# First step of feed-forwards 2 to 4 with x stationary, tile by tile, inside the layer norm

## What was changed

In feed-forwards f = 1, 2 and 3, step 0 has x stationary and 256 weight columns moving, so that gate and up come out with tokens in partitions, one tile at a time. The x_hi products of tile 0 (both kinds, high and low weights) stand between the transposes of tile 0 and those of tile 1; the x_hi products of tile 1 and the two x_lo parts follow. The eight warming matmuls ahead of tile 1's transposes are gone there. The up weights of step 0 are split earlier, into a ring slot of their own and over the loaded unit. Their h is turned by four TensorE transposes behind the gate product of step 1. The signals of two semaphores, s_wri and s_spare, are joined in one.

```diff
+                if f > 0 and (kind, s_) == (1, 0):
+                    units.append((k, src, (f_mm[1], NSTEP * f + 1)))
+                    units.append((0, None, (f_mm[1], NSTEP * f + 1)))
...
-        def norm_pe(pe, L):
-            for t in range(TT):
-                keep_warm(pe, WARM[t])
+        def norm_pe(pe, L, tiles=range(TT), warm=None):
+            for t in [tiles] if isinstance(tiles, int) else tiles:
+                keep_warm(pe, WARM[t] if warm is None else warm)
...
         def ffn_act(act, f):
-            split_act(act, f, 1, 0)
+            if f == 0:
+                split_act(act, f, 1, 0)
             for s_ in range(NSTEP):
                 c = NSTEP * f + s_
+                by_tile = f > 0 and s_ == 0
                 act.wait_ge(f_mm[0], c + 1)
                 if c:
                     act.wait_ge(f_h, c)
                 nc.scalar.activation(silu, up_bank(0, s_)[:].rearrange("p (a t) -> p a t", a=2),
                                      ACT.Silu).then_inc(f_silu, 1)
                 split_act(act, f, *((0, s_ + 1) if s_ < NSTEP - 1 else (2, s_)))
-                act.wait_ge(f_h, c + 1)
-                nc.scalar.activation(h_hi[:, s_ % 2], h_raw, ACT.Copy).then_inc(f_hhi, 1)
-                if s_ < NSTEP - 1:
-                    split_act(act, f, 1, s_ + 1)
-                    split_act(act, f, 2, s_)
+                if by_tile:
+                    split_act(act, f, 1, 1)
+                    act.wait_ge(f_turn, f)
+                    nc.scalar.activation(h_hi[:, 0], h_turned, ACT.Copy).then_inc(f_hhi, 1)
+                    split_act(act, f, 2, 0)
+                else:
+                    act.wait_ge(f_h, c + 1)
+                    nc.scalar.activation(h_hi[:, s_ % 2], h_raw, ACT.Copy).then_inc(f_hhi, 1)
+                    if s_ < NSTEP - 1:
+                        split_act(act, f, 1, s_ + 1)
+                        split_act(act, f, 2, s_)
+                if f == 1 and s_ == NSTEP - 2:
+                    split_act(act, 2, 1, 0)
...
+        def norm_and_ffn_pe(pe, f, L):
+            n_split = SPLIT_NORMS.index(L)
+
+            def first_of_tile(t, part):
+                x = xp_[part]
+                for k in range(KT):
+                    if k % 4 == 0:
+                        if part == 0:
+                            pe.wait_ge(G["ln_evac"], 4 * L + 2 * t + k // 4 + 1)
+                        else:
+                            pe.wait_ge(G["ln_lo"], 4 * n_split + 2 * (k // 4) + t + 1)
+                    for kind in range(2):
+                        for n, w in enumerate(place_of(f, kind, 0)[0:2 - part]):
+                            i = nc.tensor.matmul(bank[kind][:, t * FSTEP:(t + 1) * FSTEP], x[:, k, t * P:(t + 1) * P],
+                                                 w[:, k * FSTEP:(k + 1) * FSTEP],
+                                                 start=(t == 0 and part == 0 and k == 0 and n == 0),
+                                                 stop=(part == 1 and k == KT - 1), skip_group_check=True)
+                        if part == 1 and t == 1 and k == KT - 1:
+                            i.then_inc(f_mm[kind], 1)
+
+            norm_pe(pe, L, 0)
+            pe.wait_ge(f_lo[0], NSTEP * f + 1)
+            pe.wait_ge(f_lo[1], NSTEP * f + 1)
+            first_of_tile(0, 0)
+            norm_pe(pe, L, 1, 0)
+            first_of_tile(1, 0)
+            first_of_tile(0, 1)
+            first_of_tile(1, 1)
+            ffn_pe(pe, f, L)
...
-            up_first()
-            up(1, 0, base)
+            if f == 0:
+                up_first()
+                up(1, 0, base)
             for s_ in (1, 2):
                 up(0, s_, base + s_)
+                if f > 0 and s_ == 1:
+                    pe.wait_ge(f_h, base + 1)
+                    for m in range(2):
+                        for t in range(TT):
+                            i = nc.tensor.transpose(h_turned[:, m, t * P:(t + 1) * P], h_raw[:, t, m * P:(m + 1) * P], ident[:])
+                    i.then_inc(f_turn, 1)
                 up(1, s_, base + s_)
...
             ffn_first_act(act, 3)
+            split_act(act, 3, 1, 0)
             norm_evac_act(act, 6)
...
             ffn_first_dve(dve, 3)
+            split_dve(dve, 3, 1, 0)
             norm_dve(dve, own, 6, ALPHA_2)
```

More of the change, by code:

```diff
@@ L144, in build @@
         landed = [sem(f"landed{i}") for i in range(RING)]
+        s_side = sem("s_side")
         s_x, s_misc, s_gbrow, s_out = sem("s_x"), sem("s_misc"), sem("s_gbrow"), sem("s_out")
@@ L215, in build @@
         spare = nc.alloc_sbuf_tensor_at("spare", [P, 4, UNIT], F32, offset=parts_at - KT * T * 4)
-        s_spare = sem("s_spare")
         def spare_view(j, half):
@@ L267, in sync_program @@
                             sp.dma_start(wri[k0 - row:k1 - row, gate, :, col:col + j1 - j0],
-                                          blocks[m, k0 - m * BW:k1 - m * BW, :, j0 - m * BW:j1 - m * BW]).then_inc(s_wri, 16)
+                                          blocks[m, k0 - m * BW:k1 - m * BW, :, j0 - m * BW:j1 - m * BW]).then_inc(s_side, 16)
                 if n >= RING:
@@ L318, in sync_program @@
                 for j, w in enumerate((w1, w3)):
-                    sp.dma_start(spare_view(j, half), w[2, :, 4 * half:4 * half + 4, :]).then_inc(s_spare, 16)
+                    sp.dma_start(spare_view(j, half), w[2, :, 4 * half:4 * half + 4, :]).then_inc(s_side, 16)
             for e in (3, 4):
@@ L364, in build @@
         f_silu, f_h, f_hhi, f_hlo = sem("ffn_silu"), sem("ffn_h"), sem("ffn_hhi"), sem("ffn_hlo")
+        f_turn = sem("ffn_turn")
         ml = {n: sem("ml_" + n) for n in ("xT", "gp", "af", "l", "logf", "cum", "diag", "q", "k", "v", "o", "qs", "ks", "vs",
@@ L393, in add_ffn @@
                     src, k = out2[f][:, 2 * s_:2 * s_ + 2, :], 2
-                units.append((k, src, (f_lo[kind], NSTEP * f + s_ + 1)))
+                if f > 0 and (kind, s_) == (1, 0):
+                    units.append((k, src, (f_mm[1], NSTEP * f + 1)))
+                    units.append((0, None, (f_mm[1], NSTEP * f + 1)))
+                else:
+                    units.append((k, src, (f_lo[kind], NSTEP * f + s_ + 1)))
         def add_split(key, k, src, used):
@@ L624, in build @@
         wri = x_parts[:, 0:4 * GATE_COLS].rearrange("p (g q j) -> p g q j", g=2, q=2)
-        s_wri, s_wzero = sem("s_wri"), sem("s_wzero")
+        s_wzero = sem("s_wzero")
         s_par, s_parT, s_xT0, s_xT0b = sem("s_par"), sem("s_parT"), sem("s_xT0"), sem("s_xT0b")
@@ L672, in gates_of @@
                 if q == 0:
-                    pe.wait_ge(s_wri, 16 * GATE_PIECES)
+                    pe.wait_ge(s_side, 16 * GATE_PIECES)
                     pe.wait_ge(s_parT, 2)
@@ L899, in early_hidden @@
                         if e == 2 and k == 0 and j == 0:
-                            pe.wait_ge(s_spare, 64)
+                            pe.wait_ge(s_side, 16 * GATE_PIECES + 64)
                         w = unit_view(n, 4) if e < 2 else spare_view(j, k // 4)
@@ L1235, in place_of @@
         def place_of(f, kind, s_):
-            return slots(f)[0 if kind == 2 and s_ == NSTEP - 1 else kind]
+            if f > 0 and (kind, s_) == (1, 0):
+                n = at_unit["f", f, 1, 0]
+                return ring_r[:, (n + 1) % RING, :], ring_r[:, n % RING, :]
+            return [part[:] for part in slots(f)[0 if kind == 2 and s_ == NSTEP - 1 else kind]]
         def up_bank(kind, s_):
@@ L1247, in slot_free @@
                 act.wait_ge(f_mm[2], (NSTEP - 2) * f + s_)
+            elif f > 0 and (kind, s_) == (1, 1):
+                act.wait_ge(G["ln_in"], 4 * (NORM_AFTER[f - 1] + 1))
             elif s_ > 0:
                 act.wait_ge(f_mm[kind], NSTEP * f + s_)
-            elif f > 0 and kind > 0:
+            elif f > 0 and kind == 2:
                 act.wait_ge(G["ln_in"], 4 * (NORM_AFTER[f - 1] + 1))
-            elif f > 0:
+            elif f > 0 and kind == 0:
                 act.wait_ge(f_mm[1], NSTEP * f)
@@ L1257, in split_act @@
             here(act, n)
+            if f > 0 and (kind, s_) == (1, 0):
+                here(act, n + 1)
             slot_free(act, f, kind, s_)
-            nc.scalar.activation(place_of(f, kind, s_)[0][:], unit(n), ACT.Copy).then_inc(f_hi[kind], 1)
+            nc.scalar.activation(place_of(f, kind, s_)[0], unit(n), ACT.Copy).then_inc(f_hi[kind], 1)
         def split_dve(dve, f, kind, s_):
@@ L1264, in split_dve @@
             hi, lo = place_of(f, kind, s_)
-            nc.vector.tensor_tensor(lo[:], unit(n), hi[:].bitcast(F32), ALU.subtract) \
-                .then_inc(f_lo[kind], 1)
+            nc.vector.tensor_tensor(lo, unit(n), hi.bitcast(F32), ALU.subtract).then_inc(f_lo[kind], 1)
         def ffn_first_act(act, f):
@@ L1294, in ffn_dve @@
         def ffn_dve(dve, f):
-            split_dve(dve, f, 1, 0)
+            if f == 0:
+                split_dve(dve, f, 1, 0)
             for s_ in range(NSTEP):
                 c = NSTEP * f + s_
```

(30 more changed lines are left out.)

## The program it belongs to

```python
def swiglu(x, w_in, w_out):
    gu = x @ w_in
    g, u = gu[..., :D_FF], gu[..., D_FF:]          # D_FF = 2816
    return (jax.nn.silu(g) * u) @ w_out

def second_block(x, ...):
    for l in range(DEPTH_2):                       # DEPTH_2 = 2
        x = layer_norm_2(ALPHA_2 * x + 0.5 * swiglu(x, ffn_w_in[l, 0], ffn_w_out[l, 0]), ...)
        y = mlstm_mixer(x, ...) if l == 0 else window_attention(x, ...)
        x = layer_norm_2(ALPHA_2 * x + y, ...)
        x = layer_norm_2(ALPHA_2 * x + 0.5 * swiglu(x, ffn_w_in[l, 1], ffn_w_out[l, 1]), ...)
    return x
```

## Baseline

| | |
|---|---|
| median of 3 runs | 1694.35 us (1694.08 to 1695.98) |
| the profiled execution's own time | 1697.26 us |
| its span in the profile | 1695.5 us |
| granted TensorE clock, mean | 0.976 |
| PE busy | 1592.3 us (94%) |
| DVE busy | 779.7 us (46%) |
| ACT busy | 505.8 us (30%) |
| chain that ended last: PE, DMA, DVE | 67%, 14%, 10% |

### One profiled run, no edit

How to read it: one execution, slowest core, us unless ns; L and a number is a source line. 1 busy time by engine, 2 the same in 40 slices (tenths; PEclk the granted TensorE clock), 3 DMA queues, 4 the chain that set the end, 5 groups by cost and what they waited for, 6 DMA issues and landing times.

```text
span 1695.5 us, 21971 instructions
## 1 busy us (share of the span) xinstructions
PE 1592.3 (94%) x9238; PEld 1172.1 (69%) x9238; DVE 779.7 (46%) x1028; ACT 505.8 (30%) x573; POOL 61.4 (4%) x104
## 2 busy tenths in 40 slices
PE   8997899999999998999998899999999997899997
PEld 7744433333333336999896689998999986689997
DVE  1584411111111116544656675456544566564445
ACT  1251100000000003334354234342443435433432
POOL 2000000000000000000000000000000000000000
PEclk9997899999999999999999999999999998999999
DMA  6705799999999999753223578554554221387500
GB/s 198 250 1 232 290 415 429 428 429 429 428 428 429 429 412 353 268 183 114 75 78 122 174 243 292 185 185 161 202 190 157 98 76 74 100 288 264 193 0 26
DMA packets 149457, 395.27 MB, mean 233 GB/s; under 512 B 9442, under 2 KB 109920, under 8 KB 136592
## 3 DMA queue, kind: packets, MB, share of 16 engines
q1 hardware_dynamic: 146656, 385.67, 60.5%
q0 software_dynamic: 2736, 8.68, 1.4%
HBM read 393.28 MB, written 1.05 MB: 233 GB/s over the span
## 4 chain that ended last, share of the span: by engine, by line
PE 67%; DMA 14%; DVE 10%; issue 3%; SPq 3%; ACT 2%; POOL 1%; POOLq 0%; DVEq 0%; ACTq 0%
PE bank L1355 29%; DMA ring<-in_moe_w_dram 14%; PE bank L1368 12%; PE bank L885 8%; PE bank L914 2%; PE bank L697 2%; SPq L267 2%; PE bank L1343 2%; PE bank L1575 1%; PE bank L902 1%; PE bank L644 1%; PE bank L1900 1%; PE bank L934 1%; DVE stats L539 1%; PE bank L683 1%
## 5 line engine op out<-in xcount | busy, mean ns | idle before, releaser
L885 PE MATMUL bank<-ring,arena 128*64 128x512 f32 x928 | 228.4, 596 | 9.5 <-DMA ring<-in_moe_w_dram 9.5
L1355 PE MATMUL bank<-x_hi,split_u_hi 128*128 128x256 f32 x688 | 194.9, 283 | 0.0
L1355 PE MATMUL bank<-x_hi,split_u_lo 128*128 128x256 f32 x688 | 194.7, 283 | 0.0
L1355 PE MATMUL bank<-x_lo,split_u_hi 128*128 128x256 f32 x688 | 194.7, 283 | 0.0
L1355 PE MATMUL bank<-x_lo,split_g_hi 128*128 128x256 f32 x656 | 185.6, 283 | 0.0
L1355 PE MATMUL bank<-x_hi,split_g_lo 128*128 128x256 f32 x656 | 185.6, 283 | 0.0
L1355 PE MATMUL bank<-x_hi,split_g_hi 128*128 128x256 f32 x656 | 185.6, 283 | 0.0
L885 PEld LDWEIGHTS bank<-ring,arena 128*64 128x64 f32 x928 | 69.3, 137 | 146.3 <-issue 114.7
L1265 DVE TENSOR_TENSOR split_g_lo<-ring,split_g_hi 128x2048 fp32r<-128x2048 f32 x47 | 107.7, 2292 | 127.7 <-ACT split_g_hi L1259 127.7
L1115 DVE SCALAR_TENSOR_TENSOR arena<-arena,work 128x256 f32<-128x256 f32 x32 | 15.5, 485 | 287.7 <-PE bank L934 287.7
L1265 DVE TENSOR_TENSOR split_u_lo<-ring,split_u_hi 128x2048 fp32r<-128x2048 f32 x45 | 103.1, 2292 | 69.0 <-ACT split_u_hi L1259 69.0
(11 more groups left out here) (352 smaller groups left out, 2504.8 us busy)
## 6 DMA issues: line engine op xcount, KB each, us to landing
ring<-in_moe_w_dram SPq DMA_DIRECT2D x92, 2048.0 KB, 19.1
ring<-in_ffn_w_in_dram SPq DMA_DIRECT2D x88, 1024.0 KB, 5.5
ring<-in_ffn_w_out_dram SPq DMA_DIRECT2D x44, 1024.0 KB, 5.5
ring<-in_ml_w_in_dram SPq DMA_DIRECT2D x12, 1024.0 KB, 5.2
ring<-in_rec_w_in_dram SPq DMA_DIRECT2D x10, 1024.0 KB, 11.6
ring<-in_at_w_in_dram SPq DMA_DIRECT2D x6, 1024.0 KB, 5.2
ring<-in_rec_w_out_dram SPq DMA_DIRECT2D x5, 1024.0 KB, 13.6
gb_row<-in_ln_g_dram POOLq DMA_DIRECT2D x8, 512.0 KB, 7.3
```

The costliest lines, as they stand in the source:

```text
L885: i = nc.tensor.matmul(bank[4 + p][64 * j:64 * j + 64, :], xe[p][:, k, :], unit_view(n, 4)[:, k % 4, :], start=(k == 0), stop=(k == KT - 1))
L1355: i = nc.tensor.matmul(up_bank(kind, s_)[:, m * T:(m + 1) * T], w, xp_[b][:, k, :], start=(k == 0 and j == 0), stop=(k == KT - 1 and j == 2))
```

## On the chip

Slower: a run takes 0.75% more time than it did.

The changed kernel takes 1707.17 us (median of 4 runs, 1706.12 to 1708.95) where the kernel before, timed beside it, takes 1694.21 us: a ratio of 1.0075, with a 95% interval of 1.0062 to 1.0089. It is slower by 13 us.

The account below looks back on a forecast made before the run. TensorE was taken to bound the feed-forwards. Losses of 4.2 us around step 0, 2 us from the early split and 3 us from the slow clock summed to about 9 us slower: 1703 us, range 1697 to 1707.

Parts of the forecast that it names:

- The saving: Step 0 of three feed-forwards: 32 of 96 matmuls move into TensorE's gap ahead of tile 1, saving 3.84 us in each.
- The stand: Behind step 0 in three feed-forwards: TensorE waits about 4.7 us for the low part of the next gate weights.
- The transposes of h: Four TensorE transposes in each of three feed-forwards: 0.66 us in the profile row, counted as 0.5 us in the loss.
- The early split: VectorE ahead of the norm: 2.29 us of split against 1.25 us spare costs about 1 us at f=3, as much at f=1.
- The half clock: Behind most of three new stalls: TensorE at 0.60 clock for 3.8 us, 1.5 us each; 3 us net of the fuller gap's saving.
- The other side: Next gate weights ready about when step 0 ends, no stall: about 8 us saved, 1686 us; faster by over 0.2%: 0.06.
- the sum of 9 us: Whole kernel: losses of 4.2 + 2 + 3 make it about 9 us slower; chance of slower by over 0.2%: 0.82.

## Looking back

### Why the prediction was right, and which of its terms was too small

The kernel became slower because step 0's gate and up products now end together. The next gate weights go into the slot that the gate product reads, so silu, their high part and their low part (4.8 us) begin only when TensorE has nothing else to run. That delay by itself, put into the kernel before with nothing else changed, cost 20.3 us over three feed-forwards (1715.82 against 1695.54 us); the changed kernel with only its matmuls reordered, gate ahead of up, took 1688.27 us, 19 us less than as it stood and 7.3 us less than the kernel before.

Point by point:

- *The saving, 32 matmuls x 0.12 us = 3.84 us in each feed-forward.* Right. 64 matmuls were left behind the transposes, in 7.70 us, and those moved ahead hardly held up tile 1: in f=2 the feed-forward ahead ran 2.85 us later than before (its last gate and up products began at 1161.22 instead of 1158.37), the first four transposes of tile 1 came 3.55 us later (1189.91 instead of 1186.36), but the last four, on which step 0 waits, again 2.85 us later (1190.66 instead of 1187.81).
- *The stand, about 4.7 us.* Right: 4.70 us of idle time in the trace, 4.80 us in the chain, three times. It could be read ahead of the run from the profile before, where silu, high part and low part took the 4.76 us behind the gate product's end, hidden by the up product.
- *The transposes of h, 0.5 us* (0.66 in the row that it read them from). 0.44 us.
- *The early split, about 1 us each at f=1 and f=3.* Too large: the norm ahead of f=3 began 0.87 us later than the attention ahead of it explains (1494.15 against 1484.75, while the last attention row of VectorE came 8.53 us later), and the norm ahead of f=1 lost 0.59 us (its last transposes came 1.06 us earlier than before, where the split just ahead of it had begun 1.65 us earlier, 975.34 instead of 976.99).
- *The half clock, 3 us net for "most of" the three stands.* This is the mis-sized term. It was taken from a stretch of the mLSTM at 0.60 of the clock for 3.8 us, 1.5 us each. It came behind all three, at 0.50 to 0.53, and the product behind took 2.66, 2.42 and 1.64 us longer: 6.7 us. With the stand filled by matmuls whose results nobody uses, its length unchanged, the kernel took 1700.46 us, 6.7 us less than without. What the fuller gap gave back is one place, the start of f=3: before, the gate product of step 0 took 6.82 us for 5.75 and the last four transposes 1.11 us for 0.66, 1.5 us in all. The kernel before with the late signal shows it again (6.64 and 1.11 us), and no kernel with the moved matmuls does. So the net is 6.7 less 1.5, or 5.2 us against 3.
- *The other side: without a stand about 8 us saved, 1686 us.* Right: with gate ahead of up the stand is down to 0.98 us, and 7.3 us were saved.

The Trainium skill, TensorE: Matmul & The Clock Gate, section "HAM oscillation — how this bites in real kernels", says that a wait for a DMA between bursts of matmuls can put the array back to its lower clock, so that the next burst starts slow. Here the wait is for split weights, and the traces agree: 0.50 to 0.53 behind each stand of 4.7 us, and 1.00 where it was filled or cut to 0.98 us.

So the sum of 9 us was 4 us short, in the right direction: 13 us were measured, and the median of 1707.17 us lies at the very end of the range, 1707, with nothing to spare. Step 0 with its stand and transposes cost 3 x (4.80 + 0.44 - 3.84) = 4.2 us, as forecast; the clock cost 2.2 us more than forecast, the early split some 0.5 us less (0.87 + 0.59 against 2). These measured terms add up to 10.9 us, and some 2 of the 13 stay open. In the profile of the changed kernel the attention ahead of f=3 is 2 us longer than before, most of it in the first product behind its norm, which took 7.25 us at a clock of 0.76 instead of 5.74. None of the profiles of the four other kernels shows that (5.74 or 5.75 us in each), so no run shows whether the change brings it.

### What to carry to other kernels

Filling a gap ahead of a stage is worth what it takes off the stage's end only if every resource that the stage releases early is still released early. Two products run in turns end together, and whatever waited for the first (a buffer, an evacuation, the next operands) now waits for both; run the product whose buffer is wanted next to its end first. In the profile before, look for the chain that is hidden behind the second product: its length, less what still covers it, is the new stall, and on TensorE the price of such a stall is its length plus the slow clock behind it. Here all six stands of 4.7 us, three in the changed kernel and three in the kernel before with the late signal, had half the clock behind them, and in the changed kernel that cost another 1.6 to 2.7 us each; so count it behind every such stall, and not behind most. The stretches at a low clock in the profile before (0.60 for 3.8 us, 0.50 for 3.2 us) would have given 1.5 to 1.6 us each, the low end only.

### What the runs showed of the hardware that was not expected

The half clock behind the stands did not come of the weight loads: in the kernel before with the late signal it came after a stand with a DMA share of 0.00 as after one with 1.11, and with the stand filled or cut to 0.98 us the clock was full at shares of up to 1.09. And a matmul on f32 operands with the identity, 128 columns, counts as two records in the trace (72 for 36) and took 8.04 / 36 = 0.22 us, while a product matmul with 256 moving columns of the rounded type took 0.12 us: a filler is sized by its own row, not by the products beside it.
